# Constant products on TensorE ahead of the first norm and inside the expert routing

## What was changed

A helper `idle_products` multiplies columns of a constant table by the identity into a given bank, without signalling anyone. It is called at seven places in the routing, with widths of 512 or 256 columns, and ahead of the first norm's sums 20 products of a 128x128 tile of ones are made between the wait for the tile and the wait for the squares. Each goes to a bank that a later matmul of TensorE writes anew. At `ss1` and `xitems` the bank is opened earlier than before.

```diff
@@ -676,10 +676,17 @@
                     last = nc.tensor.transpose(b[:, j * P:(j + 1) * P], modsb[:, j * P:(j + 1) * P], ident)
                 last.then_inc(turn_filled, 1)
 
+            def idle_products(b, n, w):
+
+                for _ in range(n):
+                    mm(b[:, 0:w], ident, consts[:, 0:w], start=True, stop=True)
+
             def input_squares():
                 pe.wait_ge(ones_set, 1)
+                b = open_turn("ss1")
+                for _ in range(20):
+                    mm(b[:, 0:P], ones[:, :], ones[:, :], start=True, stop=True)
                 pe.wait_ge(xsq_summed, 1)
-                b = open_turn("ss1")
                 mm(b[:, 0:T], ones[:, :], hT[:, 0, :], start=True, stop=False)
                 mm(b[:, 0:T], ones[:, :], hT[:, 1, :], start=False, stop=True).then_inc(turn_filled, 1)
 
@@ -943,12 +950,14 @@
                 elif f > 3:
                     raw_logits(f - 1)
             raw_logits(DC - 1)
+            idle_products(open_turn("lflip"), 1, 512)
             b = open_turn("ss2")
             pe.wait_ge(x2sq_added, DC - 2)
             quarter_sums(b, sq[0], True, False)
             pe.wait_ge(x2sq_ready, DC)
             quarter_sums(b, sq[(DC - 1) % 2 + 1], False, True).then_inc(turn_filled, 1)
             wait_taken(pe, TURN["logits"])
+            idle_products(bank_of("lflip"), 1, 512)
             pe.wait_ge(r4_ready, 1)
             for g in range(4):
                 b = open_turn(f"spread{g}")
@@ -965,6 +974,7 @@
                 last = mm(b[0:tn, p * E:(p + 1) * E], logT[:, t0:t0 + tn], ident[0:E, 0:E], start=False, stop=True,
                           skip_group_check=True)
             last.then_inc(turn_filled, 1)
+            idle_products(open_turn("tok00"), 3, 512)
             for q in range(2):
                 for p, (t0, tn) in enumerate(TILES):
                     b = open_turn(f"tok{p}{q}")
@@ -1071,6 +1081,7 @@
 
             X = NI
             b = open_turn("count")
+            idle_products(b, 1, 256)
             for s in range(3):
                 mm(b[0:E, 0:2], sel[:, s, :], ones[:, 0:2], start=(s == 0), stop=False)
             mm(b[0:E, 1:2], C("tie", 1), ones[0:1, 0:1], start=False, stop=False)
@@ -1100,13 +1112,15 @@
             mm(b[0:1, 2:3 + E], nitems[0:E, 0, :], places_upto[0:E, 0, :], start=True, stop=True)
             mm(b[0:1, 3 + E:3 + 2 * E], C("e_col", E), at_place[0:E, 0, :], start=True, stop=True).then_inc(turn_filled, 1)
             flip_gathered(0)
+            b = open_turn("xitems")
+            idle_products(b, 1, 256)
             pe.wait_ge(ohi_ready, 1)
-            b = open_turn("xitems")
             mm(b[0:96, X:2 * X], place_of[0:E, 0, :], ohi_from[0:E, :], start=True, stop=True)
             mm(b[:, 0:X], startrep[0:E, 0, :], ohi_from[0:E, :], start=True, stop=True).then_inc(turn_filled, 1)
             _, first = nc.values_load_multi_w_load_instructions(itemtab[0:1, 0:3], engines=[mybir.EngineType.PE],
                                                                 min_val=0, max_val=NI - 1)
             pe.wait_ge(selw_copied, 1)
+            idle_products(open_turn("tile0"), 1, 512)
             wait_taken(pe, TURN["xitems"])
             for p, (t0, tn) in enumerate(TILES):
                 mm(open_turn(f"tile{p}")[0:tn, 0:X], posT[part(p), 0:tn], OHI[part(p), :], start=True, stop=True,
```

## The program it belongs to

```python
def _rmsnorm(x, g):
    r = lax.rsqrt(jnp.mean(xf * xf, axis=-1, keepdims=True) + EPS)
    return (xf * r).astype(x.dtype) * g
...
def _moe(h, r_w, r_b, w_gu, b_gu, w_dn, b_dn):
    logits = (h @ r_w + r_b).astype(jnp.float32)
    top_v, top_i = lax.top_k(logits, TOP_K)          # 4 of 32
    top_w = jax.nn.softmax(top_v, axis=-1)
    combine = jnp.sum(one_hot(top_i, N_EXPERTS) * top_w[..., None], axis=-2)
    for e in range(N_EXPERTS):
        gu = h @ w_gu[e] + b_gu[e]
        gate = jnp.minimum(gu[..., :D_FF], 7.0)
        up = jnp.clip(gu[..., D_FF:], -7.0, 7.0)
        act = (up + 1.0) * (gate * jax.nn.sigmoid(1.702 * gate))
        out = out + combine[..., e:e + 1] * (act @ w_dn[e] + b_dn[e])
    return out
...
def _trunk_layer(x, c, ...):
    sh1, sc1, gt1, sh2, sc2, gt2 = split(silu(c) @ ada_w + ada_b, 6)
    h = _rmsnorm(x, n1) * (1.0 + sc1) + sh1
    z = h @ w_in                       # two recurrent branches follow, merged by gates
    x = x + gt1 * (merged @ w_out)
    h2 = _rmsnorm(x, n2) * (1.0 + sc2) + sh2
    return x + gt2 * _moe(h2, ...)
```

## Baseline

| | us |
|---|---|
| median of 3 runs | 1347.33 |
| lowest and highest | 1345.86, 1347.41 |
| the profiled execution's own time | 1345.23 |
| its span in the trace | 1343.4 |
| TensorE busy | 1241.8 (92%) |
| VectorE busy | 512.0 (38%) |
| ScalarE busy | 280.9 (21%) |
| mean granted TensorE clock, share of full | 0.966 |
| mean HBM traffic | 350 GB/s |

### One profiled run, no edit

One profiled execution on the slowest core, in us unless ns is written; L12 is line 12 of the kernel. 1 busy time (PEld: TensorE's weight loads), 2 busy tenths in 40 slices (PEclk: granted clock), 3 DMA queues, 4 the chain that ended last, 5 costly groups with the idle time before them and its releaser, 6 DMA issues.

```text
span 1343.4 us, 29572 instructions
## 1 busy us (share of the span) xinstructions
PE 1241.8 (92%) x12027; PEld 573.5 (43%) x12027; DVE 512.0 (38%) x1203; ACT 280.9 (21%) x537; POOL 22.6 (2%) x38
## 2 busy tenths in 40 slices
PE   5999999999979999999988797969999999999995
PEld 3555567667643333333333232323343333333432
DVE  3243343333553344333333132323344333334435
ACT  1230032110032222222221121212222222222222
POOL 0000110011000000000000000000000000000000
PEclk9999999899969999999998898989999999999998
DMA  9978452233199999998999999999999999999994
GB/s 375 413 303 333 150 202 70 89 134 145 50 382 408 422 379 421 398 421 362 421 421 421 421 421 421 422 421 421 421 421 421 421 422 421 421 421 402 416 414 192
DMA packets 72424, 471.49 MB, mean 351 GB/s; under 512 B 8016, under 2 KB 8160, under 8 KB 21056
## 3 DMA queue, kind: packets, MB, share of 16 engines
q1 hardware_dynamic: 69632, 462.53, 83.8%
q0 software_dynamic: 2432, 7.75, 2.1%
q10 hardware_dynamic: 288, 0.11, 0.0%
HBM read 465.52 MB, written 4.85 MB: 350 GB/s over the span
## 4 chain that ended last, share of the span: by engine, by line
PE 69%; DMA 17%; SPq 8%; DVE 2%; issue 2%; ACT 1%; DVEq 0%; ACTq 0%
PE bank L1046 21%; DMA ring<-in_exp_w_dn 12%; PE bank L1064 11%; PE bank L751 10%; SPq L519 7%; PE bank L1020 4%; DMA arena<-in_exp_w_dn 4%; PE bank L1006 4%; PE bank L700 3%; PE bank L886 3%; PE bank L749 2%; PE bank L929 2%; PE bank L1027 2%; PE bank L1055 1%; PE bank L1040 1%
## 5 line engine op out<-in xcount | busy, mean ns | idle before, releaser
L1046 PE MATMUL bank<-ring,arena 128*32 128x512 f32 x2176 | 259.5, 622 | 16.9 <-DMA ring<-in_exp_w_gu 16.9
L1809 DVE TENSOR_SCALAR arena<-bank 128x256 f32<-128x256 f32 x56 | 23.8, 425 | 499.3 <-PE bank L1046 499.3
L1803 DVE TENSOR_TENSOR gates<-gates,bank 128x1280 f32<-128x1280 f32 x112 | 166.6, 1488 | 88.0 <-PE bank L1020 88.0
L1046 PE MATMUL bank<-arena 128*32 128x512 f32 x1408 | 162.9, 605 | 9.8 <-DMA arena<-in_exp_w_gu 9.8
L1064 PE MATMUL bank<-ring,arena 128*32 128x256 f32 x2240 | 136.8, 382 | 16.2 <-ACT arena L1330 9.0
L1046 PEld LDWEIGHTS bank<-ring,arena 128*32 128x32 f32 x2176 | 66.6, 113 | 184.6 <-issue 141.4
L751 PE MATMUL bank<-arena,ring 128*128 128x320 f32 (+1 forms) x464 | 132.6, 443 | 2.4 <-DVE arena L1522 2.4
L751 PEld LDWEIGHTS bank<-arena,ring 128*128 128x128 f32 (+1 forms) x464 | 86.8, 191 | 47.1 <-issue 11.9
L1327 ACT ACTIVATE arena<-arena 128x256 f32<-128x256 f32 x56 | 23.4, 417 | 399.8 <-DVE arena L1809 399.8
L1064 PEld LDWEIGHTS bank<-ring,arena 128*32 128x32 f32 x2240 | 64.8, 109 | 78.3 <-ACT arena L1330 17.2
L1020 PE MATMUL bank<-arena 32*128 32x320 f32 x904 | 92.7, 480 | 0.7 <-issue 0.7
(11 more groups left out here) (302 smaller groups left out, 993.4 us busy)
## 6 DMA issues: line engine op xcount, KB each, us to landing
ring<-in_exp_w_gu SPq DMA_DIRECT2D x152, 1024.0 KB, 24.7
arena<-in_exp_w_gu SPq DMA_DIRECT2D x104, 1024.0 KB, 25.8
ring<-in_exp_w_dn SPq DMA_DIRECT2D x80, 1024.0 KB, 19.3
arena<-in_exp_w_dn SPq DMA_DIRECT2D x48, 1024.0 KB, 19.8
ring<-in_ada_w SPq DMA_DIRECT2D x24, 1024.0 KB, 19.3
ring<-in_w_in SPq DMA_DIRECT2D x18, 1024.0 KB, 11.5
ring<-in_w_out SPq DMA_DIRECT2D x4, 1024.0 KB, 7.3
ring<-in_w_in SPq DMA_DIRECT2D x4, 528.0 KB, 11.4
```

The costliest lines, as they stand in the source:

```text
L1046: last = mm(out[part(g), :, :], h2g[:, chunk(k)], w[:, :, columns(g)], start=False, stop=(k == DC - 1), tile_position=(0, CAP * g))
L1803: TT(acc, acc, upper[:, :, 0:T], ALU.add).then_inc(summed, 1)
```

## Timing with the edit

New time over old: 1.0036, so close to no change.

The change makes the kernel slower. The median went from 1346.59 us to 1350.96 us (7 executions each); the ratio is 1.0036 with a 95% interval of 1.0025 to 1.0048, so between 3.4 and 6.5 us are lost. (The ratio is an estimate over all executions and need not be the quotient of the two medians.)

The account below looks back on a forecast made before the run. It took the routing as bound by small hand-offs between TensorE and VectorE at a reduced clock. Savings less added products start items 3.5 to 4.5 us earlier, most reaching the end: 1344.0 us, range 1340.5 to 1348.0.

Parts of the forecast that it names:

- items 3.5 to 4.5 us earlier: End of the routing: the summed savings and costs let TensorE begin its items 3.5 to 4.5 us earlier.
- the product ahead of the second norm's sums: Routing, at `ss2`: stands between the last raw logits and the sums the root needs, delaying the chain about 0.8 us.
- the rest free: Routing: the products other than those at `ss2`, `count` and `posT` fall into waits.
- the 1.3 us: First gather in the routing: gives back 1.3 us if the clock stays up, 2.79 us against 1.46 at full clock.
- the transposes got faster: Routing's 24 transposes, 5.10 us: halve if the clock stays up, paying back only 0.8 us since VectorE's selection ends last.
- the weight flips: Routing, ahead of the first item: the weight flips give back 0.5 us if the clock stays up.
- the small products: Routing, up to the first item: the small products give back 1.5 us if the clock stays up.
- 0.4 us of 1.5: First item: gives back 1.5 us if the clock stays up, 8.34 us against 6.87.
- nothing is gained: Start of the kernel: no gain, since the adaLN half waits for its weights until 17.84 us whatever the norm does.
- its sentence on the other side: Clock falls anyway, chain products run at half clock, first projection is slow: adds about 3 us, to 1350 us; slower 0.17.
- The way to the end: After the first item: most of the earlier start reaches the kernel's end, discounted for the clock falling again.
- the gap that the prediction wanted to close: DMA's gap at 397 to 404 us: closes as slots come free earlier, about 3 us of transfer.

## Afterwards

### Why the prediction was wrong

It forecast 1344.0 us, 3.3 us faster, and gave 0.17 to a slower kernel; measured were 1350.96 us, 0.36% slower. The main cause is in two halves of about equal size. With the 20 products at the start alone the kernel was 0.18% slower, with the routing's products alone also 0.18% (each interval from 0.04 or 0.05% to 0.31%); together that is the 0.36% of the whole change. In the routing the loss is time that products took on the chain of waits: in the trace TensorE needed 4.41 us more from the last raw logits to its first item, where items 3.5 to 4.5 us earlier were forecast. At the start it is a granted clock that fell ahead of the first projection. Both shares are known no better than these intervals.

**In the routing, the products were taken to fall into waits.** The prediction put 0.8 us on the product ahead of the second norm's sums, 0.4 us each on those at `count` and `posT`, and called the rest free. The one ahead of the sums measured 1.06 us and those at `count` and `posT` 0.70 and 1.15 us, dearer but the right items. The step that failed is the product ahead of the last small matmuls, at `tile0`. TensorE stands idle there for over 1 us, but the product comes after the loads of registers and the waits in TensorE's own instruction stream, and starts when the idle time is over: 2.11 us passed from the first `xitems` matmul to the next one whether that was the product or not, and the product then took 2.05 us. In the eight traces VectorE's last result was there 0.58 to 1.09 us ahead of that next matmul, and ScalarE's copy, for which the stream waits behind the loads, 1.8 to 2.1 us ahead, while the 2.0 to 2.1 us stayed; so neither ends the wait. That the register loads are what fills it is read from the order of the code; no run took them away, and none moved this product alone. With only the four products on the chain the kernel was 0.22% slower, with only the three in true waits no slower at all (1.0001), and there the routing took 24.00 us instead of 25.19. The loss in the routing is of the size of those four, which ran 4.95 us on the chain of the whole change. It isn't a lower clock over the kernel: with the routing's products alone the mean granted clock of the twelve executions was 0.970, against 0.967 in the kernel before, and they were slower all the same.

**The clock was expected to stay up to the first item.** In the trace of the whole change it was 1.00 until 388 us and 0.50 at 390 to 394 us, so the gather took 2.72 us as before and nothing of the 1.3 us came back. Up to VectorE's copy of the ranks (each token's place within its expert, which TensorE counts) the forecast held: the transposes got faster, VectorE's selection then ended last, and from the last raw logits to that copy 13.49 us passed instead of 13.20. From there to the first item it failed: 16.11 us instead of 11.99, of which 3.89 are the products at `count`, `posT` and `tile0`. So nothing came of the 3.3 us that it counted there for the gather, the weight flips and the small products, two of which terms stand on no row; and the first item gave back 0.4 us of 1.5. The prediction said that the products would run at half clock if it fell; they did, at 1.15 and 2.04 us. With the routing's products alone one execution kept the clock to 398 us; there the gather took 1.43 us and the routing 25.18 us. From the copy of the ranks to the first item it took 11.69 us, 2.43 of them products, so that about 2.7 of the 3.3 us did come. So even with the clock up until just ahead of the first item there was no gain of 3.5 us; the routing came out even. The prediction had counted the savings right in kind but left out the product at `tile0` and priced the others for less than they cost.

**At the start "nothing is gained" was right, and "nothing is lost" was wrong.** The adaLN half does wait for its weights until 17.7 us. But the prediction took the waits as given. Before, TensorE worked through the landed tiles at a slow pace, half of the later one, until 16.6 us, and had next to no waits. After, the products had raised the clock, the landed tiles were done early, and in the second of two waits of 1.49 us for the next ones the clock fell; it was 0.50 from 17 to 26.5 us, right where the projection starts, which is on the chain. Its first 40 records took 12.98 us instead of 11.05. The prediction named a slow first projection only in its sentence on the other side, products at half clock in the routing and a slow projection at 1350 us; that is close to what happened, and it had 0.17. That it isn't the products themselves was shown by filling all waits up to the projection and the one behind the second adaLN flip: the granted clock stayed 1.00 and the ratio of 1.0018 became 0.9989, no loss. Filling the tile waits alone only moved the fall behind the adaLN flip, and the loss stayed (1.0017).

The prediction also rested on one trace of before whose start was luck. Three kernels whose start was unchanged showed 12.52 to 12.70 us for those 40 records against its 11.05, so the clock falls there in some executions without the products too. The 20 products made the half-clock stretch longer: 6.8 to 10.2 us in the three traces that lost time with them, none to 3.9 us in the four without. They also made low clocks more frequent: of 35 executions of the kernel before, nine had a mean granted clock of 0.965 or less, and these took 1347.4 to 1349.2 us; with the 20 products alone it was eight of twelve, at 1347.6 to 1350.0 us.

**The way to the end was right.** The items began 7.48 us late and an item 500 us later 6.65 us late. A delay of the first item becomes a delay of the kernel, because the weight transfers stop for want of slots: the queue that issues them waited up to 8.5 us at one go for TensorE's matmuls of the first item, 6.5 before, and the gap that the prediction wanted to close widened, from 356 to 277 GB/s over 396 to 416 us. How much of the delay lasts differs by trace: with the 20 products alone 4.75 us at the first item and 4.6 in the span, with the tile waits filled as well 5.18 and 2.6.

The Trainium skill, "TensorE: Matmul & The Clock Gate", Part 1, says: "the default state is throttled, and activity releases the throttle". The traces agree: the first pair of matmuls of the norm's sums took 1.40 us in the kernel before and 0.81 us behind the 20 products. What they add is that a released throttle doesn't pay where the work behind it is paced by transfers.

### What to carry to other kernels

Work that only keeps a clock up has to be placed by the instruction stream of its own engine: it fills a wait only if it stands ahead of that wait and ends before it does. Where an engine is idle because of instructions of its own, filler behind them is pure cost. And a faster clock ahead of work that transfers pace turns slow work into idle time, so the clock may be lost just where it starts to matter; either hold it all the way to the critical work or leave the stretch alone.

### What the runs showed of the hardware

- The same code gives two clocks at the same place. With the start of before, the granted clock over 22 to 25 us was 1.00 in one trace and 0.51 in another, and the 40 records of the projection's start took 11.05 and 12.70 us; the executions of before spread from 1342.45 to 1350.66 us.
- Full activity did not bring the clock back at once: in the kernel with the 20 products alone it stayed at 0.50 from 18 to 27 us, of which TensorE was busy without a gap from 22.9 us on.
- A constant float32 product of 512 columns took 1.05 to 1.12 us of the chain at full clock and 2.04 us at half, one of 256 columns 0.63 to 0.70 and 1.15 us.
- From the first `xitems` matmul to the next matmul behind the register loads 2.0 to 2.1 us passed in all eight traces, at either clock.
- The granted clock on record reads 1.00 ahead of its first change, whatever the pace: before 16.6 us the records of the adaLN product in the trace of before came at half the pace of 17 to 17.5 us, with 1.00 on record in both.
